# The boundary between two encoder layers: first norm of the second layer made inside the last MLP part, barriers left out

**Trace summary.** The page is one execution under the profiler, slowest core; times in us unless marked ns, Lnnn a source line. Parts: engine busy times, 40 slices in busy tenths (PEclk is TensorE's granted clock), DMA queues, the critical chain, the costliest instruction groups (busy, mean ns, idle before and its releaser), DMA issues.

```text
span 2656.0 us, 36294 instructions; the slowest of 8 cores (2641.0 to 2656.0 us)
## 1 busy us (share of the span) xinstructions
PE 2381.4 (90%) x11773; PEld 1127.5 (42%) x11773; DVE 1614.5 (61%) x2192; ACT 1198.4 (45%) x1678; POOL 339.5 (13%) x552
## 2 busy tenths in 40 slices
PE   3466888999999999999995789899999999999998
PEld 2222445444444444444442345444444444444544
DVE  5369584788987575666553366377887653343333
ACT  3757545656652332442225455576664232143031
POOL 1234011221112000000000001021111200000000
PEclk8778879999999999999997899999999999999999
DMA  9745665554445646355657655344435543444551
GB/s 250 230 89 153 151 174 106 115 160 101 107 97 152 149 92 118 70 114 106 108 111 187 134 146 138 85 104 117 95 71 141 98 135 72 76 73 90 127 103 64
DMA packets 179767, 319.36 MB, mean 120 GB/s; under 512 B 43832, under 2 KB 95872, under 8 KB 175488
## 3 DMA queue, kind: packets, MB, share of 16 engines
q0 software_dynamic: 62864, 160.20, 31.8%
q1 hardware_dynamic: 114416, 152.65, 20.0%
q10 hardware_dynamic: 2304, 4.20, 0.5%
HBM read 359.60 MB, written 70.35 MB: 162 GB/s over the span
## 4 chain that ended last, share of the span: by engine, by line
PE 71%; DVE 9%; DMA 6%; ACT 6%; issue 5%; SPq 2%; DVEq 0%; POOL 0%; ACTq 0%; POOLq 0%
PE ps L1021 16%; PE ps L1003 15%; PE ps L917 14%; PE ps L933 6%; PE ps L901 4%; PE ps L966 4%; DMA arena<-x 2%; PE ps L774 2%; PE ps L684 1%; DVE arena L1796 1%; PE ps L905 1%; PE ps L896 1%; PE ps L796 1%; PE ps L631 1%; DVE arena L1482 1%
## 5 line engine op out<-in xcount | busy, mean ns | idle before, releaser
L917 PE MATMUL ps<-arena 128*128 128x512 bf16 x2048 | 485.6, 379 | 2.5 <-DMA arena<-wbr 2.5
L1003 PE MATMUL ps<-arena 128*128 128x512 bf16 x2048 | 447.2, 379 | 5.3 <-DMA arena<-wff 3.0
L1021 PE MATMUL ps<-arena 128*128 128x512 bf16 x2048 | 448.3, 378 | 0.1
L1436 ACT ACTIVATE arena<-ps 128x512 f32<-128x512 f32 x256 | 152.6, 598 | 406.2 <-PE ps L1003 383.4
L1003 PEld LDWEIGHTS ps<-arena 128*128 128x128 bf16 x2048 | 198.6, 97 | 246.5 <-issue 8.4
L917 PEld LDWEIGHTS ps<-arena 128*128 128x128 bf16 x2048 | 198.9, 98 | 241.5 <-issue 7.5
L2031 DVE SCALAR_TENSOR_TENSOR arena<-ps,arena 128x512 bf16<-128x512 f32 x256 | 176.9, 692 | 203.2 <-ACT arena L1436 193.8
L1021 PEld LDWEIGHTS ps<-arena 128*128 128x128 bf16 x2048 | 198.4, 97 | 236.7 <-issue 0.7
L1297 ACT ACTIVATE arena<-ps,arena 128x512 f32<-128x512 f32 x256 | 174.4, 688 | 255.9 <-PE ps L917 254.7
L933 PE MATMUL ps<-arena 128*128 128x512 bf16 x1024 | 263.8, 380 | 1.6 <-DMA arena<-yscr 1.6
L2047 DVE SCALAR_TENSOR_TENSOR arena<-ps,arena 128x512 f32<-128x512 f32 x128 | 96.3, 752 | 254.7 <-PE ps L1021 254.7
(11 more groups left out here) (224 smaller groups left out, 3156.3 us busy)
## 6 DMA issues: line engine op xcount, KB each, us to landing
arena<-adaw POOLq DMA_DIRECT2D x160, 256.0 KB, 4.3
arena<-wff POOLq DMA_DIRECT2D x32, 1024.0 KB, 11.5
arena<-wff POOLq DMA_DIRECT2D x64, 512.0 KB, 8.8
xscr<-arena SPq DMA_DIRECT2D x8, 2048.0 KB, 17.8
arena<-angscr SPq DMA_DIRECT2D x128, 128.0 KB, 5.5
arena<-wgate POOLq DMA_DIRECT2D x64, 256.0 KB, 3.9
arena<-xscr SPq DMA_DIRECT2D x16, 1024.0 KB, 6.7
arena<-win POOLq DMA_DIRECT2D x8, 1024.0 KB, 18.8
```

The lines of the kernel that those rows point to most:

```text
L917: mm = pe.matmul(gate_bank(t), lhsT=B.wgb[w % 2][:, kc, :], rhs=B.hT[:, kc, tt * 512:(tt + 1) * 512], start=kc == 0, stop=kc == 7)
L1003: mm = pe.matmul(banks[2 + g % 3], lhsT=B.w1b[fi % 2][:, kc, fc % 4 * 128:(fc % 4 + 1) * 128], rhs=B.h2[:, kc, t2 * 512:(t2 + 1) * 512], s ...
L1021: mm = pe.matmul(banks[5 + o % 2], lhsT=w2[:, fc, :], rhs=B.f1[:, fc, t2 * 512:(t2 + 1) * 512], start=fc == 0, stop=fc == 15)
L1436: act.activation(out=B.fsq[g % 2], in_=banks[2 + g % 3], func=AF.Square).then_inc(f_act.sem, f_act.mark(l, g))
```

**Starting point.**

| | before |
|---|---|
| device time, median of 3 runs | 2659.86 us (2657.98 to 2660.93) |
| device time of the profiled execution | 2657.59 us |
| span of its slowest core | 2656.0 us |
| TensorE busy in the span | 2381.4 us, 90% |
| VectorE, ScalarE, GpSimd busy | 1614.5, 1198.4, 339.5 us |
| TensorE busy from 1400 to 1500 us, by the table of windows | 59.42 us |
| TensorE busy from 1320 to 1400 us, by the same table | 80.00 us |

**Computes.**

```python
def rmsnorm(x, g):
    r = lax.rsqrt(jnp.mean(x * x, axis=-1, keepdims=True) + EPS)
    return x * r * g

for l in range(DEPTH):                                  # DEPTH = 2
    h = rmsnorm(x, norm1_g[l]) * (1.0 + sc1) + sh1
    z = h @ w_in[l]
    zp, zs, zr, zg, zm = jnp.split(z, SPLITS, axis=-1)
    ...                                                 # four mixers; zs feeds the SSM, zm the gMLP
    x = x + g1 * (merged @ w_out[l])
    h2 = rmsnorm(x, norm2_g[l]) * (1.0 + sc2) + sh2
    f = jnp.square(jax.nn.relu(h2 @ w_ff1[l])) @ w_ff2[l]
    x = x + g2 * f
return rmsnorm(x, final_g)
```

**Patch.** The two barriers at the layer boundary are taken out. Quarters 0 and 1 of the second layer's first norm are made during the 16 outputs of the last MLP part. Quarters 2 and 3 are squared and summed chunk by chunk as the outputs end, the last chunk behind the last output. The front that is left begins with the projection of quarters 0 and 1, and normalises quarters 2 and 3 beside it. The squares lie in `B.hT` columns that are written later, and the inverse roots get a second buffer. SyncE saves quarters 0 and 1 of `x` to DRAM during the last part. GpSimd waits for single events in place of the barrier before it loads the mix weights. The diff leaves out the hunks in which only a `join` goes.

```diff
@@ -204,9 +204,11 @@
     ssb0 = A.f32(256).rearrange("p (v g h) -> p v g h", v=2, g=8)
     scc0 = A.f32(512).rearrange("p (v d g h) -> p v d g h", v=2, d=2, g=8)
     assert A.top <= top + 3088
-    A.top = top + 6656
+    A.top = top + 7184
     B.zt = [zt0, zt_buf()]
-    rms_bufs(B.s_rms[1], 1)
+    B.s_rms[1].rt = [A.f32(512) for _ in range(2)]
+    B.s_rms[1].tmp = [A.f32(512) for _ in range(2)]
+    B.s_rms[1].sqs = [B.hT[:, :, at * 512:(at + 1) * 512] for at in (3, 2, 3, 2)]
     A.top = fixed - 2048
     B.wss = [wss0, w_buf()]
...
@@ -505,12 +506,11 @@
         o_tok = flag("o_tok")
         o_out = [flag(f"o_out{i}", 16) for i in range(4)]
-        def join(P, who, stage):
-
-            P.e.drain().then_inc(joined[who].sem, joined[who].mark(stage))
-            for other in joined:
-                if other != who:
-                    P.wait_ge(joined[other], stage)
+        SQUARES_AT = {6: 0, 7: 1, 8: 2, 9: 3, 11: 4, 12: 5, 14: 6}
+        SUMS_AT = {8: 0, 9: 1, 10: 2, 11: 3, 13: 4, 14: 5, 15: 6}
+
+        def sum_bank(tt):
+            return banks[7 if tt == 3 else 0]
         def steps_at(n):
@@ -724,12 +724,36 @@
                     pe_state(P, 0, i // 3 - 6)
             pe_output(P, 0, 0)
+        def pe_late_sum(P, tt):
+            P.wait_ge(r_sq, 1, 0, tt)
+            if tt == 1:
+                P.wait_ge(r_rt, 1, 0, 0)
+            for c in range(8):
+                mm = P.e.matmul(sum_bank(tt), lhsT=B.onesb, rhs=B.s_rms[1].sqs[tt][:, c, :], start=c == 0, stop=c == 7)
+            mm.then_inc(r_sum.sem, r_sum.mark(1, 0, tt))
+
+        def pe_late_sum_chunk(P, c):
+            if c == 0:
+                P.wait_ge(r_rt, 1, 0, 1)
+                P.wait_ge(a_bt, 1, 3, 7)
+            for tt in (2, 3):
+                P.wait_ge(r_sq, 1, 0, tt, c)
+                mm = P.e.matmul(sum_bank(tt), lhsT=B.onesb, rhs=B.s_rms[1].sqs[tt][:, c, :], start=c == 0, stop=c == 7)
+                if c == 7:
+                    mm.then_inc(r_sum.sem, r_sum.mark(1, 0, tt))
+
         def pe_front(P, l):
-            pe_rms(P, l, 0, 0, B.s_rms[l])
-            for tt in range(4):
-                if tt < 3:
-                    pe_rms(P, l, 0, tt + 1, B.s_rms[l])
-                pe_zs(P, l, tt)
+            P.wait_ge(w_in, l, "wss")
+            for i in range(16):
+                if i % 4 == 0:
+                    P.wait_ge(h_ok, l, 0, i // 4)
+                if i >= 3:
+                    P.wait_ge(p_act if i % 2 == 1 else p_dve, l, "zs", i - 3)
+                for kc in range(8):
+                    mm = P.e.matmul(banks[2 + i % 3], lhsT=B.wss[l][:, kc, i % 4 * 128:(i % 4 + 1) * 128], rhs=B.hT[:, kc, i // 4 * 512:(i // 4 + 1) * 512], start=kc == 0, stop=kc == 7)
+                mm.then_inc(p_mm.sem, p_mm.mark(l, "zs", i))
+                if i == 1:
+                    pe_late_sum_chunk(P, 7)
         def pe_mix(P, l):
...
@@ -1026,13 +1049,16 @@
                             pe_rms(P, l, 1, 3, B.f_rms)
                         if l + 1 < DEPTH and i == 0:
                             pe_prep(P, l + 1, p, 7)
+                        if l + 1 < DEPTH and p == 3:
+                            if i in (2, 4):
+                                pe_late_sum(P, i // 2 - 1)
+                            if i in SUMS_AT:
+                                pe_late_sum_chunk(P, SUMS_AT[i])
                         if l + 1 == DEPTH:
                             if o == 56:
                                 pe_last_sum(P, 2)
                             for piece in last_pieces(o):
                                 pe_last_tr(P, piece)
-                if l + 1 < DEPTH:
-                    join(P, "pe", ("mlp", l))
             pe_last_tr(P, 28)
             P.wait_ge(f_dve, DEPTH - 1, "x", 62)
@@ -1063,6 +1089,31 @@
                 P.wait_ge(r_xn, l, which, tt, c)
                 h = P.e.activation(out=hT[:, c, col(tt)], in_=R.tmp[c % 2], func=AF.Identity, bias=B.modt[l][:, off + c:off + c + 1])
                 h.then_inc(h_ok.sem, h_ok.mark(l, which, tt) if c == 7 else h_ok.mark(l, which, tt, c))
+
+        def act_late_sq(P, tt):
+            P.wait_ge(f_mm, 0, "f1", 127)
+            P.wait_ge(f_dve, 0, "x", 31)
+            P.e.activation(out=B.s_rms[1].sqs[tt], in_=B.xT[:, :, tt * 512:(tt + 1) * 512], func=AF.Square).then_inc(r_sq.sem, r_sq.mark(1, 0, tt))
+
+        def act_late_sq_chunk(P, c):
+            if c == 0:
+                P.wait_ge(r_sum, 1, 0, 1)
+            for tt in (2, 3):
+                P.wait_ge(f_dve, 0, "x", 48 + 2 * c + tt - 2)
+                P.e.activation(out=B.s_rms[1].sqs[tt][:, c, :], in_=B.xT[:, c, tt * 512:(tt + 1) * 512], func=AF.Square).then_inc(r_sq.sem, r_sq.mark(1, 0, tt, c))
+
+        def act_late_rt(P, tt):
+            rt = B.s_rms[1].rt[tt % 2]
+            P.wait_ge(r_sum, 1, 0, tt)
+            if tt >= 2:
+                P.wait_ge(r_xn, 1, 0, tt - 2, 7)
+            P.e.activation(out=rt, in_=sum_bank(tt), func=AF.Ln, bias=B.epsc[:, 0:1], scale=1.0 / D).then_inc(r_ln.sem, r_ln.mark(1, 0, tt))
+            P.wait_ge(r_ln, 1, 0, tt)
+            P.e.activation(out=rt, in_=rt, func=AF.Exp, scale=-0.5).then_inc(r_rt.sem, r_rt.mark(1, 0, tt))
+
+        def act_zs_one(P, l, i):
+            P.wait_ge(p_mm, l, "zs", i)
+            P.e.activation(out=B.zt[l][:, i % 4, :, i // 4 * 64:(i // 4 + 1) * 64], in_=banks[2 + i % 3].rearrange("p (k i) -> p i k", i=8), func=AF.Copy).then_inc(p_act.sem, p_act.mark(l, "zs", i))
         def act_zs(P, l, tt):
             for j in (0, 1, 2, 3) if l == 0 else (0, 2):
@@ -1123,17 +1174,24 @@
         def act_front(P, l):
             R = B.s_rms[l]
             full = lambda tt: slice(tt * 512, (tt + 1) * 512)
-            act_rms_sq(P, l, 0, 0, R)
-            act_rms_rt(P, l, 0, 0, R)
-            for tt in range(4):
-                if tt + 1 < 4:
-                    act_rms_sq(P, l, 0, tt + 1, R)
-                act_rms_h(P, l, 0, tt, R, B.hT, full)
-                if tt > 0:
-                    act_zs(P, l, tt - 1)
-                if tt + 1 < 4:
-                    act_rms_rt(P, l, 0, tt + 1, R)
-            act_zs(P, l, 3)
+            h = lambda tt, *chunks: act_rms_h(P, l, 0, tt, R, B.hT, full, chunks)
+            act_late_sq_chunk(P, 7)
+            act_zs_one(P, l, 0)
+            act_late_rt(P, 2)
+            act_zs_one(P, l, 2)
+            act_late_rt(P, 3)
+            h(2, 0, 1)
+            act_zs_one(P, l, 4)
+            h(2, 2, 3, 4)
+            act_zs_one(P, l, 6)
+            h(2, 5, 6, 7)
+            h(3, 0)
+            act_zs_one(P, l, 8)
+            h(3, 1, 2)
+            act_zs_one(P, l, 10)
+            h(3, 3, 4, 5, 6, 7)
+            act_zs_one(P, l, 12)
+            act_zs_one(P, l, 14)
         def act_params(P, l, part):
@@ -1212,6 +1270,19 @@
                 act_late_near(P, l, 4 * p + at // 3)
             if at % 3 == 0 and 1 <= at // 3 < 5:
                 act_late_sine(P, l, 4 * p + at // 3 - 1)
+
+        def act_late_norm(P, i):
+            R = B.s_rms[1]
+            full = lambda tt: slice(tt * 512, (tt + 1) * 512)
+            if i in (0, 1):
+                act_late_sq(P, i)
+            if i in (3, 6):
+                act_late_rt(P, i // 3 - 1)
+            if 3 <= i < 11:
+                c = (i - 3) % 4 * 2
+                act_rms_h(P, 1, 0, (i - 3) // 4, R, B.hT, full, (c, c + 1))
+            if i in SQUARES_AT:
+                act_late_sq_chunk(P, SQUARES_AT[i])
         def act_states(P, l, u):
             b = u % 2
...
@@ -1453,6 +1523,8 @@
                             act_rms_sq(P, l, 1, 3, B.f_rms)
                         if l + 1 < DEPTH:
                             act_late_angles(P, l + 1, p, 32 + o % 16)
+                            if p == 3:
+                                act_late_norm(P, o % 16)
                         if l + 1 == DEPTH and o in (49, 51, 53, 55):
                             act_last_sq(P, 2, (o - 49) // 2)
                         if l + 1 == DEPTH and o == 56:
...
@@ -1526,11 +1596,29 @@
                     dve_angle(P, 2 + s // 2)
         def dve_front(P, l):
-            for tt in range(4):
-                dve_rms(P, l, 0, tt, B.s_rms[l])
-                if tt > 0:
-                    dve_zs(P, l, tt - 1)
-            dve_zs(P, l, 3)
+            def zs(i):
+                P.wait_ge(p_mm, l, "zs", i)
+                P.e.tensor_copy(out=B.zt[l][:, i % 4, :, i // 4 * 64:(i // 4 + 1) * 64], in_=banks[2 + i % 3].rearrange("p (k i) -> p i k", i=8)).then_inc(p_dve.sem, p_dve.mark(l, "zs", i))
+
+            def norm(tt, *chunks):
+                for c in chunks:
+                    dve_rms_part(P, l, 0, tt, B.s_rms[l], c)
+
+            zs(1)
+            norm(2, 0, 1)
+            zs(3)
+            norm(2, 2, 3)
+            zs(5)
+            norm(2, 4, 5)
+            zs(7)
+            norm(2, 6, 7)
+            norm(3, 0)
+            zs(9)
+            norm(3, 1, 2, 3)
+            zs(11)
+            norm(3, 4, 5, 6, 7)
```

(46 more changed lines are left out.)

**Forecast.** Where the change acts, a serial chain of small steps, not TensorE, was taken as the bound: 82.2 less 40.5 less 8.7 is 33 us saved, so 2627 us, 8 times in 10 between 2614 and 2643 us.

**Effect.** Change in run time: -0.94%.

| | before | after |
|---|---|---|
| device time, median | 2659.68 us (4 runs) | 2634.94 us (4 runs) |
| ratio after / before | | 0.9906, 95% interval 0.9886 to 0.9925 |
| mean span of the 8 cores, profiled execution | 2648.1 us | 2623.4 us |
| TensorE busy | 2381.4 us | 2374.3 us |
| ScalarE busy | 1198.4 us | 1201.4 us |

The kernel became 24.7 us faster, by the medians and by the mean span of the cores alike; 2627 us was forecast. Executions in which one die ran at a lower clock, such as one of the four after with 2715.62 us, are left out of every ratio in this document. The slowest core of the profile after is core 3, that of before is core 5.

A forecast was written before the change was run, and what follows sets the result against it.

The forecast's parts named there:

- the mechanism named for it: Between last MLP output and projection: taking quarters 0 and 1 out of the serial chain saves 33 us net.
- The way from the last output to the end of the projection: At the layer boundary, last MLP output to projection end: shrinks from 82.2 us to 40.5 us.
- the inverse roots of quarter 2: Behind the last MLP output, beside the projection of quarters 0 and 1: ready after about 7 us.
- Quarters 2 and 3 were to be ready: Normalising behind the last output, about 11 us a quarter: quarter 2 ready after about 18 us, quarter 3 about 30 us.
- The last two sets of four groups: End of the projection: quarter 3's four groups take 7.1 us at full clock, up to twice that if it falls.
- The sums in the last MLP part: On TensorE in the last MLP part: 30 sum matmuls cost 6.7 us, plus 2 us of waits, 8.7 us together.
- the 2 us added for waits: In the last MLP part: TensorE's sums wait 2 us in all for late squares.
- The danger that the forecast named: Last MLP part: sums wait some 5 us at each of 9 outputs, 45 us, giving about 2670 us; chance of slower 0.03.
- The way from there to the state part, 16.3 us before, stays.: From projection end to state part: stays at 16.3 us, being a round trip through DRAM.
- Nothing behind it should give it back.: Behind the shortened chain: none of the 33 us is lost again, as the mix waits for this chain.

**Why the prediction was right, and which of its terms were wrong.**

The direction, and the mechanism named for it, were right: the kernel became 24.7 us faster because the norm of the first two quarters, with most of the squares and sums of the last two, left the path between the last MLP output and the projection (a quarter is 512 of the 2048 tokens; the projection makes `zs`, which goes to DRAM and is read back in another layout by the state part). With the barriers out but the norm put back behind the last output, the second layer's MLP started 18.8 us later than in the changed kernel, of 24.4 us that the change had won at that point; the other 5.6 us, with the barriers out and a new order of the work behind the last output, were not taken apart. With the barriers put back and the early norm kept, it started 1.1 us later, less than the cores differ among themselves. So beside the early norm, leaving the barriers out was worth next to nothing.

The size was off: 33 us were forecast, and the time came out 7.9 us above the forecast 2627 us, inside the stated range of 2614 to 2643 us. Term by term, as means of the 8 cores, counted from the first output of the last MLP part:

- **The way from the last output to the end of the projection** was to shrink from 82.2 to 40.5 us. It shrank from 81.4 to 40.9 us. The forecast gave the inverse roots of quarter 2 about 7 us without a row for it; on the slowest core these roots were done 7.9 us behind the last output. Quarters 2 and 3 were to be ready about 18 and 30 us behind it, and their projections began 18.7 and 32.0 us behind it. The last two sets of four groups took 8.43 and 8.61 us, between the 7.1 us of the full clock and twice that.
- **The sums in the last MLP part** were to cost 8.7 us with waits. They cost 6.1 us; the stretch of outputs grew from 56.2 to 62.3 us, with no wait of TensorE in its timeline, so the 2 us added for waits did not come. The danger that the forecast named, waits of 5 us at each of the 9 outputs with sums, did not show either: ScalarE, 16.98 us busy of 20, was still ahead.
- **"The way from there to the state part, 16.3 us before, stays."** This is the step that failed. It became 22.8 us. The forecast took the way for a round trip of its own length and did not ask what else moves at that time. In the kernel before, 8.4 MB of `x` and 4.3 MB of weights had 82 us to move, and when `zs` went out the DMA engines had little else to do (a share of 0.29 and 0.34 in the two windows from 1460 to 1500 us). Now half of the `x` save and all of the weights fall into about 45 us, and `zs` meets their end; the DMA share is 1.09 and 0.93 in the two windows of 20 us before 1460 us. With the save cut from 4.2 to 0.5 MB the way took 13.3 us, and with 2.2 MB of weights held until `zs` was back, 13.7 us. So the traffic costs some 9 us, and 16.3 us would not have stayed without it either.
- **How the traffic reaches `zs`.** In the changed kernel SyncE waits for the save to land before it sends `zs`. The save landed 2.5 us behind the end of the projection on the mean of the cores, and the last write of `zs` went out 8.0 us behind it. That wait alone is not the cause: with the save issued earlier it landed 5.4 us ahead of the projection's end and the last write of `zs` went out 1.8 us behind it, but the writes then took 10.3 us in place of 4.6, and the way was 22.5 us. With the weights held only until the save had landed it was 22.1 us. A kernel in which `zs` goes out without waiting for the save, all else as it is, was not run.
- **"Nothing behind it should give it back."** A little was given back. TensorE begins the state part at the lower clock, 1.87 us for 8 matmuls where it was 1.05 us. From the first to the sixth group of 8 of the state part the mean went from 36.5 to 39.2 us, 2.7 us more. The order of the work decides this here, not the length of the wait: with the small save TensorE waited only 6.0 us (core 1) and the first group took 1.87 us too, while with the barriers back, where 32 matmuls of the next fills run straight before the state part as in the kernel before, it took 1.05 us. With them back the six groups took 37.1 us, so most of these 2.7 us belong to the second barrier that was left out.

The sum closes: from 81.4 to 40.9 us is 40.4 us by the unrounded means, less 6.1, less 22.8 - 16.3 = 6.5, less 2.7, is about 25 us from the first output to the sixth group; the second layer's MLP starts 24.4 us sooner and the program ends 24.7 us sooner. By luck, what the sum-matmuls cost less than forecast, 2.6 us, hid part of the 9.2 us by which the way of `zs` and the clock went against it.

**What to carry to other kernels.**

When a serial chain is shortened, list the transfers that used to move under it. Their bytes do not shrink with the chain, and what was free cover becomes the next limit, here after 41 of 82 us. In the two kernels that changed only the order of the save and the weights, another transfer waited in its place and the gain was at most 0.5 us at the second layer's MLP. Fewer bytes helped, 8.4 us at that point; weights moved behind the way of `zs` gave 2.2 us there, as the state part's own tables come over the same engines. Whether bytes moved to a stretch with idle DMA engines would help was not run. And a barrier that is plain to see in the timeline, here with 5.77 and 10.52 us of idle TensorE, may cost next to nothing, here 1.1 us, if what follows it waits for something else anyhow.

**What the runs showed of the hardware.**

- Transfers from two queues slowed each other strongly here. The 4.2 MB save of `x` on SyncE's queue took 33.0 us beside 2.2 MB of weight loads on GpSimd's and 19.2 us with these held back, on core 3. The writes of `zs` needed 2.4 to 2.7 us from the last issue to the first read in the three kernels in which nothing large ran beside them, and 11.0 us beside the loads. The Trainium skill, "DMA: Bandwidth & Descriptors", section "Queues, rings and completion order", says that each DMA engine takes turns between the queues that have work for it; the stretched save and writes agree with that, though no run here shows the turns themselves.
- The granted clock of TensorE was 0.62 in the window in which it was busy 2.36 of 20 us, so mostly at 1.2 GHz of its levels of 1.2 and 2.4 GHz, and the first 16 state matmuls behind its wait of 16.38 us took 1.87 us for 8, against 1.05 us later. In the kernel with the barriers back, the 32 fill matmuls came directly before the state part, and there it ran at 1.05 us from its first group on. There it was the fills that ran slower behind a wait of 10.52 us, 9.61 us in place of 7.07 us at the higher level.
